# One more weight block beside the first gated FFN, and queries ahead of keys in the latent attention

**Profile.** One profiled execution on the slowest core, in us unless ns is written; L12 is line 12 of the kernel. 1 busy time (PEld: TensorE's weight loads), 2 busy tenths in 40 slices (PEclk: granted clock), 3 DMA queues, 4 the chain that ended last, 5 costly groups with the idle time before them and its releaser, 6 DMA issues.

```text
span 3924.4 us, 45303 instructions
## 1 busy us (share of the span) xinstructions
PE 3769.1 (96%) x18912; PEld 3081.2 (79%) x18912; DVE 1708.0 (44%) x2614; ACT 1480.9 (38%) x2355; POOL 239.6 (6%) x191
## 2 busy tenths in 40 slices
PE   7998889999998999999989999999999999999998
PEld 6898767888887977788766768878886676887887
DVE  5326735544544136544445443343334444334332
ACT  5245423332323236323345533232324544224232
POOL 0000000000000000000000001120110000112011
PEclk8999989999999999999999999999999999999999
DMA  5330022333321222223311123323221122332332
GB/s 197 104 113 2 17 70 70 108 120 124 111 86 55 89 68 71 85 92 102 100 51 53 60 73 97 105 83 100 95 98 55 44 70 70 100 105 86 97 96 81
DMA packets 108701, 333.95 MB, mean 85 GB/s; under 512 B 11472, under 2 KB 26704, under 8 KB 108368
## 3 DMA queue, kind: packets, MB, share of 16 engines
q1 hardware_dynamic: 108496, 331.06, 26.4%
HBM read 327.35 MB, written 2.10 MB: 84 GB/s over the span
## 4 chain that ended last, share of the span: by engine, by line
PE 91%; DVE 5%; ACT 3%; issue 1%; DMA 1%; POOL 0%; SPq 0%; DVEq 0%; ACTq 0%
PE ps L599 67%; PE ps L635 6%; PE ps L683 2%; PE ps L618 2%; PE ps L644 1%; PE ps L1165 1%; PE ps L992 1%; PE ps L827 1%; PE ps L1013 1%; PE ps L1001 1%; PE ps L854 1%; DMA raw<-weights_d 1%; PE ps L1086 1%; PE ps L1089 1%; PE ps L1108 1%
## 5 line engine op out<-in xcount | busy, mean ns | idle before, releaser
L2067 DVE TENSOR_TENSOR wlo<-raw,whi 128x1024 fp32r<-128x1024 f32 (+3 forms) x643 | 740.7, 1157 | 982.9 <-ACT whi L1326 982.3
L1326 ACT ACTIVATE whi<-raw 128x1024 fp32r<-128x1024 f32 (+3 forms) x643 | 620.9, 977 | 798.0 <-PE ps L599 633.3
L599 PE MATMUL ps<-bh,whi 128*128 128x512 f32 x1248 | 495.4, 397 | 0.1
L599 PE MATMUL ps<-bh,wlo 128*128 128x512 f32 x1248 | 487.3, 390 | 0.8 <-DVE wlo L2067 0.8
L599 PE MATMUL ps<-bl,whi 128*128 128x512 f32 x1248 | 487.0, 390 | 0.0
L599 PE MATMUL ps<-ah,whi 128*128 128x512 f32 (+2 forms) x1424 | 420.2, 354 | 6.9 <-ACT whi L1326 6.9
L599 PE MATMUL ps<-ah,wlo 128*128 128x512 f32 (+2 forms) x1424 | 418.6, 353 | 0.9 <-DVE wlo L2067 0.8
L599 PE MATMUL ps<-al,whi 128*128 128x512 f32 (+2 forms) x1424 | 416.3, 351 | 0.0
L599 PEld LDWEIGHTS ps<-ah,whi 128*128 128x128 f32 x1424 | 245.6, 189 | 44.6 <-ACT whi L1326 8.7
L599 PEld LDWEIGHTS ps<-bh,whi 128*128 128x128 f32 x1248 | 235.0, 188 | 57.4 <-issue 7.1
L599 PEld LDWEIGHTS ps<-bh,wlo 128*128 128x128 f32 x1248 | 234.8, 188 | 51.2 <-DVE wlo L2067 1.6
(11 more groups left out here) (348 smaller groups left out, 6131.7 us busy)
## 6 DMA issues: line engine op xcount, KB each, us to landing
raw<-weights_d SPq DMA_DIRECT2D x543, 512.0 KB, 3.4
raw<-weights_d SPq DMA_DIRECT2D x48, 256.0 KB, 2.6
raw<-weights_d SPq DMA_DIRECT2D x44, 192.0 KB, 2.4
x<-nab_d SPq DMA_DIRECT2D x24, 256.0 KB, 2.7
x<-x_t_d SPq DMA_DIRECT2D x4, 1024.0 KB, 6.0
dt<-rtab_d SPq DMA_DIRECT2D x16, 256.0 KB, 2.9
out_d<-x SPq DMA_DIRECT2D x4, 512.0 KB, 3.1
nvb<-nv SPq DMA_DIRECT2D x6, 256.0 KB, 4.5
```

Of the source, the lines that this page charges most:

```text
L599: m = e.matmul(p[:, 0:n], tiles(w, i)[:, k, :], xs[:, x0 + k, c0:c0 + n], start=pi == 0 and k == 0 and ti == 0, stop=i == job and k == kt ...
L1326: e.activation(flat(WHI, j), raw(j), ACT.Copy).then_inc(q.did("hi", j))
L2067: e.tensor_tensor(flat(WLO, j), raw(j), flat(WHI, j).bitcast(F32), ALU.subtract).then_inc(q.did("lo", j))
```

**Old kernel.**

| what | before |
|---|---|
| time, median of 3 runs | 3926.22 us (3924.59 to 3929.96) |
| profiled execution, time / span | 3926.22 us / 3924.4 us |
| mean granted clock of TensorE | 0.982 |
| busy: PE / DVE / ACT / POOL | 3769.1 / 1708.0 / 1480.9 / 239.6 us |
| chain of waits, share of PE | 91% |
| first FFN, first pair of blocks begins / third block begins | 614.36 / 633.40 us |
| one ada block, its first multiplication to the next block's | 652.03 to 652.95 us |
| latent attention of layer 0, first scores | 2059.51 us |

**Reference program.**

```python
def conv_ffn(h, w_in, conv_w, conv_b, w_out):   # first block, 768 tokens (256 context + 512 latent)
    # two halves of h @ w_in; one through a 3-tap conv and SiLU, times the other, @ w_out
    ...
mod_l = (sc_lat @ ada_w[i] + ada_b[i])          # modulation, 6 * 1024 columns for each layer i
...
# second block, latent attention, 512 tokens, 8 heads, two layers
q = (rmsnorm(c_q, mla_q_norm_g[l]) @ mla_w_uq[l]).reshape(B, S, MLA_HEADS, MLA_NOPE + MLA_ROPE)
kv = (rmsnorm(c_kv, mla_kv_norm_g[l]) @ mla_w_ukv[l]).reshape(B, S, MLA_HEADS, MLA_NOPE + MLA_V)
k_rot = jnp.broadcast_to(apply_rope(k_pe[:, :, None, :], cos_m, sin_m), (B, S, MLA_HEADS, MLA_ROPE))
q_a = jnp.concatenate([q[..., :MLA_NOPE], apply_rope(q[..., MLA_NOPE:], cos_m, sin_m)], axis=-1)
k_a = jnp.concatenate([kv[..., :MLA_NOPE], k_rot], axis=-1)
y_a = causal_softmax_attention(q_a, k_a, kv[..., MLA_NOPE:], (MLA_NOPE + MLA_ROPE) ** -0.5).reshape(B, S, -1)
```

**Change tried.** Two edits, each made in the plan and in the programs of all engines. In `conv_ffn` an ada block also stands behind the very first pair of FFN blocks (before, the first stood behind the third block), so all later ada blocks of this FFN move one place forward; their number stays. In the latent attention each pair of heads projects its queries ahead of its keys, the next pair's queries move from item 4j + 2 to item 4j, and the rotated part of the queries of heads 4 to 7 moves from item 0 to item 2 (its rotation stays at item 3).

```diff
--- before.py
+++ after.py
@@ -121,8 +121,7 @@
                 if j % 11:
                     beside(side)
                 S("ffn_w_in", (i,), 0, 8, plain(FF + 128 * j), next(turn))
-                if j:
-                    beside(side)
+                beside(side)
             if half:
                 turn = turns(6, width)
             for ct in range(8):
@@ -179,14 +178,14 @@
             S("mla_w_uq_2", (l,), 0, 3, [("c", 96 * h + 64, 32) for h in range(4 * g, 4 * g + 4)], (7,))
 
         def pair(j):
+            S("mla_w_uq_2", (l,), 0, 3, [("c", 96 * h, 64) for h in (2 * j, 2 * j + 1)], (7,))
             S("mla_w_ukv_2", (l,), 0, 2, [("c", 128 * h, 64) for h in (2 * j, 2 * j + 1)], (7 if j else 5,))
-            S("mla_w_uq_2", (l,), 0, 3, [("c", 96 * h, 64) for h in (2 * j, 2 * j + 1)], (7,))
 
         rope_queries(0)
         S("mla_w_ukv_2", (l,), 0, 2, [("c", 128 * h + 64, 64) for h in range(8)], (0, 1, 2, 3))
         for j in range(4):
             pair(j)
-            if j == 0:
+            if j == 1:
                 rope_queries(1)
         for j in range(4):
             S("w_in_2", (l,), 0, 8, plain(IN_OFF[3] + 128 * j), (7,))
@@ -942,8 +941,7 @@
                         if j:
                             beside(fill)
                         lin("ffn_w_in", H, ready, segs)
-                    if half or j:
-                        beside(fill)
+                    beside(fill)
 
                 def y_of(k):
                     return [("fl", i, 11 * half + k, si) for si in range(len(segs))]
@@ -1114,9 +1112,8 @@
             next(rope)
             lin_tok("mla_w_ukv_2", C, cr, 1, TOK4, 3)
             next(rope, None)
+            m_queries()
             m_keys()
-            m_queries()
-            rope = m_rope(1)
             for n in range(16 + 3):
                 if n < 16:
                     m_scores(n)
@@ -1127,12 +1124,15 @@
                 if n >= 3:
                     m_values(n - 3)
                 j, i = divmod(n, 4)
-                if n in (0, 3):
-                    next(rope, None)
+                if j < 3 and i == 0:
+                    m_queries()
                 if j < 3 and i == 1:
                     m_keys()
-                if j < 3 and i == 2:
-                    m_queries()
+                if j == 0 and i == 2:
+                    rope = m_rope(1)
+                    next(rope)
+                if j == 0 and i == 3:
+                    next(rope, None)
 
 
             q.note(f"end_mla{l}", "pe")
@@ -1650,8 +1650,7 @@
                         if jj:
                             beside(fill)
                         value_in(chunk("ffn_w_in"), n)
-                    if n:
-                        beside(fill)
+                    beside(fill)
 
                 def out_ct(ct):
                     chunk("ffn_w_out")
@@ -1859,8 +1858,8 @@
                 q.wait_ge(("mm", i), *f2)
                 e.activation(VM[:, ti, :], PS[b], ACT.Copy).then_inc(q.did("ev", i, ti))
                 q.note("vm", l, ti)
+            m_queries(0)
             chunk("mla_w_ukv_2")
-            m_queries(0)
             for n in range(16 + 4):
                 if n >= 4:
                     m_values(n - 4)
@@ -1873,12 +1872,12 @@
                 if n == 17:
                     sb_keys(0)
                 j, i = divmod(n, 4)
-                if n == 0:
-                    m_rope(1)
+                if j < 3 and i == 0:
+                    m_queries(j + 1)
                 if j < 3 and i == 1:
                     chunk("mla_w_ukv_2")
-                if j < 3 and i == 2:
-                    m_queries(j + 1)
+                if j == 0 and i == 2:
+                    m_rope(1)
 
 
             q.note(f"end_mla{l}", "act")
@@ -2595,9 +2593,8 @@
             next(rope)
             chunk("mla_w_ukv_2")
             next(rope, None)
+            chunk("mla_w_uq_2")
             m_keys(0)
-            chunk("mla_w_uq_2")
-            rope = m_rope(1)
             for n in range(16 + 4):
                 if n < 16:
                     m_scores(n)
```

**Outcome.** Run time went up by 0.60%.

| | before | after |
|---|---|---|
| median of 6 runs | 3929.61 us (3924.59 to 3931.90) | 3953.18 us (3949.59 to 3954.11) |
| profiled execution, time / span | 3926.22 / 3924.4 us | 3951.09 / 3949.3 us |
| mean granted clock | 0.982 | 0.979 |
| waits of PE, all lines of that view added | 144.3 us | 160.1 us |

The ratio is 1.0060, 95% interval 1.0047 to 1.0073: 23.6 us slower. (With three further runs the median of before came to 3929.61 instead of 3926.22 us.) The work is the same: the page of after has 18912 matrix multiplications, as that of before has.

A forecast was written before the change was run, and what follows sets the result against it. TensorE was taken to set the end, holding 91% of the chain of waits, so only its idle time and clock count. 3926.2 + 8.7 us (FFN), with 0 for the attention, gave 3934.9 us, range 3929.5 to 3938.5 us.

The forecast's parts named there:

- The stall behind the first pair: FFN, fourth block: PE idles about 7.1 us, half clock costs about 2.1 us, old 0.5 us wait goes; +8.7 us.
- The rest of the FFN, counted as nothing: FFN after the start: number of ada blocks unchanged, so nothing given back at the end; no further term.
- The attention, counted as 0: Latent attention: PE's work stays the same and its waits stay or change cause at equal size; 0 within 1.5 us.
- bound of 1.5 us: Latent attention: the margin given around the forecast effect of 0.
- the six waits of 1.4 us at the changes of head pair: Latent attention: PE's largest wait, ended by VectorE's own order, should stay at 1.4 us at each of six changes.
- the wait before the first scores: Latent attention: passes from the queries' copy on ScalarE to the keys' on VectorE, of the same size.
- the forecast's strongest counter-case: Attention: moved queries let VectorE clear all six waits, 8.6 us, giving 3926.3 us; no own chance, within 0.2% had 0.35.

**Why the prediction was wrong.**

The change made the kernel 23.6 us slower (ratio 1.0060, 1.0047 to 1.0073) where 8.7 us was forecast. The main cause is the FFN edit: alone it took +18.1 us (11 to 25 us). It makes PE wait 7.0 us behind the first pair of FFN blocks, and four more times, 8.6 us in all, in the output product of the FFN's first half; part of the work behind such waits then runs at half clock. The prediction had the first of these two costs and not the second.

- **The stall behind the first pair: right in mechanism and size.** The forecast was that PE idles about 7.1 us behind the short ada block, until ScalarE has evacuated the first pair and makes the high part of the fourth block, and that it then works at half clock for about 4.5 us: 8.7 us in all. The trace shows a wait of 6.98 us, until 642.32, and the granted clock at 0.50 from about 640.4 to 647.2 us, so 4.9 us into the new work. The kernel with nothing but this moved block took +9.4 us (5.9 to 13.0 us). With the weight parts made ahead of the evacuation, the block order left alone, the wait vanished and the kernel stood at +1.6 us (-2.8 to +5.5 us), so the program order of ScalarE, and of VectorE behind it, was the cause. The Trainium skill, "PSUM — Partial Sum Buffer", section "Engine vs sequencer instructions", calls the queues of ScalarE, VectorE and GpSimd "strict FIFO"; the trace agrees, as the copy that PE waits for starts at 641.23, right behind the last evacuation at 640.91.

- **The rest of the FFN, counted as nothing: the step that failed.** The prediction said that the number of ada blocks is unchanged, so that nothing is given back at the FFN's end, and had no term for where the later blocks come to stand. But the early block shifts the whole sequence by one. Four ada blocks make one group in one PSUM bank, and VectorE copies the bank out (`rows`) before the next group may start. In the output product of the first half, two ada blocks stand beside each column tile. Before, a pair was always blocks 1 and 2 or 3 and 4 of a group, and the copy had a column tile's large multiplications to hide behind. After, every second pair is block 4 and block 1 of the next group: the second must wait for the copy, which stands on VectorE behind a 1.23 us `wlo` of its own program. That is 2.15 us, four times, 8.6 us of waits where there were none. A kernel with only this shift, and no stall at the start, took +12.6 us (8.3 to 16.9 us) and showed the same four waits; the kernel with only the stall showed none of them. The waits account for 8.6 of the 12.6 us. The other 4 us are half clock behind some of them, by estimate: the mean granted clock of the 135 us around the waits was 0.97 in that kernel's profile and 1.00 before. The two parts alone, 9.4 and 12.6 us, add to 22.0 us against 18.1 us for both together, inside the intervals.

- **The attention, counted as 0: right on the waits; whether its bound of 1.5 us held is open.** The forecast that the six waits of 1.4 us at the changes of head pair stay, as VectorE's own order ends them, held exactly (8.6 us in 6 times, before and after), and the wait before the first scores passed from the queries' copy to the keys' at the same 0.9 us. So the forecast's strongest counter-case, that these 8.6 us would fall away, did not come. The attention edit alone took +1.2 us (-2.4 to +4.7) and, compared again, +3.5 us (0 to +6.7); the bound given was 1.5 us. The profiles show no new wait, only more time at half clock: in the 110 us from layer 0's first scores the mean granted clock was 0.91 in the profile of the whole change against 0.98 before, an estimated 7.7 us in that execution, for which the prediction had no term.

- **What stays open.** The whole change took 23.6 us, the FFN edit alone 18.1 us; the 5.5 us between them lie within the interval of the latter (11 to 25 us), so they need no cause of their own. With both FFN costs taken out, though, the change still took +7.5 us (3.9 to 11.0 us), and the same kernel without the attention edit +3.1 us (-0.4 to +6.7). Neither has longer waits of PE than the kernel before by over 1 us (143.4 and 145.0 us against 144.3). What is left is the clock, and whether the new order of queries and keys lowers it is not shown: in layer 0 the four profiles with the new order had means of 0.95, 0.94, 0.94 and 0.91, and the six with the old order 0.98 three times and 0.94 three times.

**What to carry to other kernels.**

When one item goes into a filler sequence early, all later items move. Redo the match between the filler's own periods (here a group of four in one bank) and the slots they fall into (here two at a time), not only the gap where the new item stands. A short block in the last prefetched buffer leaves the next block to be prepared behind whatever stands ahead of it in ScalarE's program: compare the block's length with that stretch, and if it is shorter, move the preparation ahead, which here took the cost from 9.4 us to 1.6 us without touching the block order.

**What was unexpected of the hardware.**

The same waits of PE left different clocks. In the 110 us from the first scores of the attention of layer 0, PE waited 6.4 to 6.8 us in every profile (three waits of 1.4 us the longest), but the mean granted clock was 0.98, 0.95, 0.94 or 0.91. Kernels with the same attention code differed: it was 0.98 before, and 0.94 with only the early ada block and the early weight parts in the FFN, 1400 us ahead:

```profile
2060.00:2170.00 110.00, 103.90 (x601) 68.92 (x602) 50.77 (x161) 59.45 (x152) 1.27 (x1) 0.94 0.16 49
```

The difference of 0.04 is 4.4 us, as much as the whole effect of the attention edit that was to be measured. The four waits of 2.15 us in the FFN's output product show it too: the mean clock of the 135 us around them was 1.00 with the whole change, 0.97 with the shifted blocks alone and 0.96 with the FFN edit alone.

The clock of one and the same kernel differs from run to run, too. The times of the kernel before spread over 3920.8 to 3934.3 us in 23 runs, and follow the mean granted clock of each run: 0.983 in the fastest, 0.979 in the four slowest. The Trainium skill, "TensorE: Matmul & The Clock Gate", section "What's actually happening", says that one and the same kernel measures differing numbers of slow multiplications at its start from run to run; in which stages the runs of this kernel differ no run here shows, as only one execution of each kernel has a profile.

So a difference of a few us between two kernels of this length says little from a handful of runs, and a mean clock from one profile says nothing of the edit before a second kernel with the same code in that stage shows the same.
